# Newton steps of two reciprocal roots moved from VectorE to GpSimd in a hybrid decoder layer

## Chip, cores and metric

One NeuronCore of one Trainium2 chip runs the whole program in one launch. The metric is device time in microseconds, the median of repeated executions; the profile is of one execution.

## What is computed

One layer of a decoder over a prompt of 2048 tokens (16 meta tokens in front) and 8 sample sequences with 8192 cached tokens each. Input rows are normalised, projected once, and feed two groups of four heads: HGRN2 (a gated recurrence) and differential attention. The results are normalised by head, gated, projected by `w_out`, added to the input, and normalised again:

```
def rms_norm(x, w):
    xf = x.astype(F32)
    y = xf * lax.rsqrt(jnp.mean(xf * xf, axis=-1, keepdims=True) + EPS)
    return (y * w.astype(F32)).astype(x.dtype)

xn = rms_norm(h, norm_w[l])
proj = jnp.einsum('btd,de->bte', xn, w_in[l])
...
out = jnp.einsum('bte,ed->btd', jnp.concatenate([y_rec, y_att], axis=-1), w_out[l])
return h + out, S_new, k_new, v_new
...
y_prompt = rms_norm(hp, final_norm_w)[:, N_META:]
```

The change concerns the `rsqrt` of the first `rms_norm` (one number for each of 128 rows of a tile) and that of the last one.

## The kernel before

The program is written by hand, engine by engine, with semaphores; what an engine issues stands in program order. Rows are handled in 16 tiles of 128.

**Attention phase** (about 60 to 1050 us), one pass for each tile `t`, and in it one for each head `h`. TensorE computes scores, transposes the weights and multiplies them with the values; between these it projects the next tile (`project_a`, L413). VectorE takes row maxima of the scores (`row_max`, L1376 and L1378), then ScalarE takes exponents (`exponents`, L1031), for which TensorE waits before it overwrites the score banks (L453, L458). From `t` = 8 on, the keys of a head fall into two pieces. Beside this the cached keys and values of the samples are streamed through: VectorE multiplies keys with the query and sums (`key_slot`, L1357 and L1362), TensorE multiplies values with staged weights (`value_quad`, L516; from `t` = 4 on).

The value pages of this phase are loaded from GpSimd's queue (`value_pages`): page numbers are read into registers (`TENSOR_LOAD`), then four DMAs of 256 KB (L1944) fill `Vt`, which holds just one quad. So the pages of a quad can be asked for once TensorE has used the quad before. There are four quads to a tile. In an ordinary tile the third quad is asked for before the projected values are stored (`v_store`, L1947), and the fourth after it. In an opening tile (`t` % 4 == 0, where a new sample begins) the third quad is asked for after `v_store`, and TensorE wants it at the start of head 3. GpSimd issues, at the end of each tile:

```
if t % 4:
    value_pages(t, 4)
if t + 1 < NT:
    pool.wait_ge(pj_free, pj.done((2, t + 1)))
    v_store(t + 1)
if t % 4 == 0:
    value_pages(t, 4)
value_pages(t, 6)
```

VectorE computes the root of tile `t + 2` at the end of head 2 (`chain_x`, 11 instructions of one element on each of 128 partitions: L1334, L1323, and three times L1325 to L1327) ahead of the row maximum of head 3; the rows are scaled with it in head 3 (`scale_x`, L1346).

**Second phase** (1100 to 1990 us), one pass for each tile (`b_tile`). TensorE projects the tile (L741), builds the recurrence in eight levels (L851) between which it does the output projection of the tile before (L812); VectorE computes the levels' factors and does key slots between. All cached pages of this phase come from SyncE's queue. At the end of a tile VectorE updates the state (L1807), does key slot 7, and computes the root of the finished rows of the tile before and scales them (`final_norm`, 11 instructions and L1718). The next tile begins with key slot 0 (in an opening tile also `d_max`, L1469, `d_max_all` and `d_close`) and `head_norm` (again a root, of four elements, L1665). GpSimd stores the finished rows when `y_out` says so, and loads the rows of the next tile into the same buffer.

**Tail** (1990 to 2113 us): the last 24 rows, the samples' state updates in a loop of eight (`own_key`, L1881, L1890, L935), the last pages of values (half of them from GpSimd's queue), and the last output. `final_norm(NT - 2)` stands ahead of the tail's `d_max`, and `final_norm(NT - 1)` ahead of `own_key(0)`.

## Time and profile before

| | us |
|---|---|
| median of 3 runs (lowest, highest) | 2117.64 (2114.46, 2125.52) |
| profiled execution | 2115.08 |
| its span | 2113.5 |
| TensorE busy | 1931.5, 91% |
| VectorE busy | 1610.6, 76% |
| ScalarE busy | 522.1, 25% |
| GpSimd busy | 232.1, 11% |

The busy shares are of the span. A wait is read from the idle time ahead of an instruction and from what ended it; issuing of DMAs and loading of registers does not count as busy.

### The profile page before, as it was taken

How to read it: one execution, taken by the hardware profiler on the slowest of the kernel's cores; microseconds unless marked ns; L12 is line 12 of the kernel's file. 1: busy time of each engine (PE TensorE's matmuls, PEld its weight loads, DVE VectorE, ACT ScalarE, POOL GpSimd, SP SyncE). 2: the span in 40 equal slices, each digit the busy share in tenths (PEclk: the TensorE clock that was granted, in tenths of full speed). 3: DMA queues.
4: the chain of work that ended last, by engine and by line, in shares of the span. 5: the costliest groups of instructions: out<-in, count | busy, mean ns of one | idle time of the engine just before them, and what ended most of it. 6: DMA issues, size and time to landing. Idle time of an engine off the chain costs nothing.

```text
span 2113.5 us, 31697 instructions
## 1 busy us (share of the span) xinstructions
PE 1931.5 (91%) x9642; PEld 1193.9 (56%) x9642; DVE 1610.6 (76%) x3464; ACT 522.1 (25%) x1290; POOL 232.1 (11%) x448
## 2 busy tenths in 40 slices
PE   7899999988998988987787999999999999999887
PEld 4445445544444454544465777677667777677543
DVE  3688767776777787877758888888889887988853
ACT  2233323333333433433320111111111111111110
POOL 1000122211111111111040000000000000000030
PEclk9999999999899999998898999999999999999978
DMA  6354566644344334355365565555555555555573
GB/s 236 120 165 159 162 199 207 195 142 141 130 150 155 119 115 160 118 191 214 100 205 170 174 194 181 173 185 180 170 190 174 176 183 175 182 187 186 162 240 123
DMA packets 166687, 358.69 MB, mean 170 GB/s; under 512 B 21188, under 2 KB 26068, under 8 KB 166528
## 3 DMA queue, kind: packets, MB, share of 16 engines
q1 hardware_dynamic: 132112, 241.46, 35.3%
q0 software_dynamic: 34416, 115.29, 16.6%
q8 instruction: 78, 1.28, 0.3%
q14 instruction: 81, 0.66, 0.1%
HBM read 324.62 MB, written 32.05 MB: 169 GB/s over the span
## 4 chain that ended last, share of the span: by engine, by line
PE 39%; DVE 9%; ACT 2%; issue 1%; SPq 0%; DMA 0%; DVEq 0%; ACTq 0%
PE PS L741 18%; PE PS L812 9%; PE PD L516 3%; PE PS L851 2%; DVE sc L1362 2%; DVE Kt L1357 2%; PE PO L873 1%; PE PS L935 1%; PE PO L874 1%; PE PS L879 1%; PE PT L756 1%; PE PS L891 1%; DVE Pr L2227 1%; DMA Kt<-in_cache_k_dram 0%; ACT normw L1209 0%
## 5 line engine op out<-in xcount | busy, mean ns | idle before, releaser
L413 PE MATMUL PT<-W,xT 128*128 128x512 f32 x960 | 441.5, 609 | 1.3 <-ACT xT L994 1.3
L1357 DVE TENSOR_TENSOR Kt<-Kt,qb 128x1024 f32<-128x1024 f32 x256 | 311.6, 1217 | 23.3 <-DMA Kt<-in_cache_k_dram 22.6
L1362 DVE TENSOR_REDUCE sc<-Kt 128x16 f32<-128x1024 f32 x256 | 312.1, 1219 | 8.0
L741 PE MATMUL PS<-W,normw 128*128 128x256 f32 x1024 | 304.6, 379 | 0.0
L413 PEld LDWEIGHTS PT<-W,xT 128*128 128x128 f32 x960 | 181.2, 197 | 198.0 <-issue 195.9
L812 PE MATMUL PS<-region 128*128 128x512 f32 x512 | 232.9, 598 | 3.4 <-ACT region L1222 3.4
L741 PEld LDWEIGHTS PS<-W,normw 128*128 128x128 f32 x1024 | 194.6, 190 | 26.4
L1031 ACT ACTIVATE Pr<-PS,negm 128x512 f32<-128x512 f32 (+7 forms) x192 | 165.3, 864 | 169.8 <-DVE negm L1376 152.2
L482 PE MATMUL PO<-region,PTs 128*128 128x128 f32 x1088 | 150.4, 290 | 28.4 <-issue 27.6
L458 PE MATMUL PS<-region,Q 64*128 64x512 f32 (+3 forms) x640 | 152.6, 589 | 14.9 <-ACT Pr L1031 14.9
L482 PEld LDWEIGHTS PO<-region,PTs 128*128 128x128 f32 x1088 | 139.1, 202 | 46.9 <-issue 35.1
L1378 DVE TENSOR_REDUCE negm<-PS 128x1 f32<-128x640 f32 (+3 forms) x64 | 65.3, 1021 | 123.5 <-PE PS L458 123.5
L741 PE MATMUL PS<-W,xbuf 128*128 128x256 f32 x512 | 153.3, 381 | 0.8 <-DVE oX L1650 0.8
L741 PE MATMUL PS<-W,xT 128*128 128x256 f32 x512 | 152.3, 379 | 0.0
L812 PEld LDWEIGHTS PS<-region 128*128 128x128 f32 x512 | 92.8, 191 | 98.0 <-issue 92.4
L1944 POOL DMA_DIRECT2D Vt<-in_cache_v_dram x192 | 103.5, 539 | 349.6 <-PE PD L516 269.7
L1048 ACT ACTIVATE PTs<-PT 128x512 f32<-128x512 f32 (+3 forms) x160 | 85.1, 532 | 211.3 <-PE PT L467 208.1
L467 PEld LDWEIGHTS PT<-ident,Pr 128*128 128x128 f32 x544 | 63.9, 147 | 120.8 <-issue 109.3
L1376 DVE TENSOR_REDUCE negm<-PS 128x1 f32<-128x1024 f32 (+7 forms) x128 | 103.5, 850 | 28.9 <-PE PS L458 28.1
L467 PE MATMUL PT<-ident,Pr 128*128 128x128 f32 x544 | 96.5, 295 | 23.4 <-DVE Pr L1409 21.0
L741 PEld LDWEIGHTS PS<-W,xbuf 128*128 128x128 f32 x512 | 95.1, 190 | 16.8 <-issue 3.4
L741 PEld LDWEIGHTS PS<-W,xT 128*128 128x128 f32 x512 | 96.0, 190 | 12.4
(377 smaller groups left out, 2388.1 us busy)
## 6 DMA issues: line engine op xcount, KB each, us to landing
Kt<-in_cache_k_dram SPq DMA_DIRECT2D x512, 256.0 KB, 3.1
Vt<-in_cache_v_dram POOLq DMA_DIRECT2D x192, 256.0 KB, 4.2
Vt<-in_cache_v_dram SPq DMA_DIRECT2D x136, 256.0 KB, 3.4
PTs<-in_cache_v_dram SPq DMA_DIRECT2D x64, 256.0 KB, 4.6
W<-in_w_in_dram SPq DMA_DIRECT2D x4, 2048.0 KB, 18.8
xT_scratch<-xT POOLq DMA_DIRECT2D x16, 512.0 KB, 6.2
W<-in_w_in_dram POOLq DMA_DIRECT2D x4, 2048.0 KB, 9.9
Pr<-in_cache_v_dram SPq DMA_DIRECT2D x32, 256.0 KB, 4.5
```

The source lines that it names most:

```text
L413: mm = pe.matmul(Pj, xT[:, c, :], W[:, b, c, :], start=(c == 0), stop=(c == DC - 1))
L458: mm = pe.matmul(PS[:, 2 * s + a, 0:n], Q[rows, h, :], KT[rows, h, first + o:first + o + n], start=not ends, stop=True, skip_group_check=ends)
L467: mm = pe.transpose(Pw[:, u:u + P], Pr[:, PLACE[t, h, c][0], o + u:o + u + P], ident[:, :])
L482: mm = pe.matmul(PO[:, h * P:(h + 1) * P], PTs[:, n % 2, u * P:(u + 1) * P], V[:, k + u, h * P:(h + 1) * P], start=(k + u == 0), stop=(k + ...
L741: mm = pe.matmul(PS[:, BANK[b], a], rowsx, W[:, b, c, a], start=(c == 0 and a.start == 0), stop=(c == DC - 1), skip_group_check=True)
L812: mm = pe.matmul(PS[0:rows, b, :], yTs[:, c, 0:rows], Wo[:, c, b * G:(b + 1) * G], start=(c == 0), stop=(c == DC - 1))
L1031: act.activation(Pr[:, PLACE[t, h, c][s], 0:w], pair(s, w), ACT.Exp, bias=negm[:, h % 2, c, s:s + 1], accum_out=total).then_inc(p_done, 1)
L1048: act.activation(PTs[:, n % 2, 0:w], Pw[:, 0:w], ACT.Copy).then_inc(pw_free, 1)
L1357: link(ve.tensor_tensor(kp, kp, qb[:, :].unsqueeze(1).to_broadcast([P, 2, G]), ALU.mult))
L1362: ve.tensor_reduce(sc[:, g % 2, bass.ds(r16, 2), :].rearrange("p a c -> p (a c)"), kp.rearrange("p a (c d) -> p (a c) d", d=64), X, ALU.ad ...
L1376: ve.tensor_reduce(m, pair(s, w), X, ALU.max, negate=True).then_inc(m_done, 1)
L1944: pool.dma_start(Vt[:, u // 2, u % 2, :], vc[bass.ds(page, 1), :, :].rearrange("a t n -> t (a n)")).then_inc(va_load[u // 2], 16)
```

## The change

For 14 tiles of the attention phase (tiles 2 to 15) and for the 16 tiles of finished rows, VectorE makes only the mean and the first guess (`seed`, two instructions), and signals. GpSimd does the three Newton steps in `root`, 12 instructions, each of which waits for the one before by a semaphore. VectorE waits for the root where it scales the rows. The reads move too: `final_norm` of a tile is now done one tile later, after key slot 0 (in an opening tile after `d_close`), ahead of `head_norm`; that of the last tile inside the loop over the samples' states, after its second turn. The roots of tiles 0 and 1, of the samples and of the heads stay as they were.

```
@@ vector
             def chain_x(j):
                 ve.wait_ge(a_ss, j + 2)
-                rsqrt(rsx[:, 0:1], ssx[:, 0:1], 1.0 / D)
+                if j == 1:
+                    rsqrt(rsx[:, 0:1], ssx[:, 0:1], 1.0 / D)
+                else:
+                    seed(0)
+
+            def seed(n):
+                xh = rsg[:, n, 0:1]
+                link(ve.tensor_scalar(xh, ssx[:, n:n + 1], 1.0 / D, EPS, ALU.mult, ALU.add))
+                ve.tensor_scalar(rsx[:, n:n + 1].bitcast(I32), xh.bitcast(I32), -0.5, RSQRT_SEED, ALU.mult, ALU.add).then_inc(seeded[n], 1)
 
             def scale_x(j):
+                if j > 1:
+                    ve.wait_ge(rooted[0], j - 1)
...
+            def final_seed(t):
+                ve.wait_ge(ssH, t + 1)
+                seed(1)
+
             def final_norm(t, rows=P):
-                ve.wait_ge(ssH, t + 1)
-                rsqrt(rs[0:rows, 0:1], ssx[0:rows, 1:2], 1.0 / D)
+                if t < NT:
+                    ve.wait_ge(rooted[1], t + 1)
+                    root = rsx[:, 1:2]
...
                 else:
                     key_slot(it, 0, g)
+                if t > 1:
+                    final_norm(t - 2)
                 if not first:
                     head_norm(ycat[:, 0:G], PO[:, :], ssR, t, gwB, rs, yB)
...
                 key_slot(it, 7, g)
                 if not first:
-                    final_norm(t - 1)
+                    final_seed(t - 1)
...
             d_close(8)
+            final_norm(NT - 2)
             head_norm(ycat[:, 0:G], PO[:, :], ssR, NT, gwB, rs, yB)
...
             add_residual(NT - 1)
-            final_norm(NT - 1)
+            final_seed(NT - 1)
...
                 link(last)
+                if b == 1:
+                    final_norm(NT - 1)
@@ gpsimd
+            def step(ins):
+                nonlocal steps
+                steps += 1
+                ins.then_inc(pool_step, 1)
+                pool.wait_ge(pool_step, steps)
+
+            def root(n, value):
+                pool.wait_ge(seeded[n], value)
+                xh, t, y = rsg[:, n, 0:1], rsg[:, n, 1:2], rsx[:, n:n + 1]
+                for i in range(3):
+                    step(pool.tensor_tensor(t, y, y, ALU.mult))
+                    step(pool.tensor_tensor(t, t, xh, ALU.mult))
+                    step(pool.tensor_scalar(t, t, -0.5, 1.5, ALU.mult, ALU.add))
+                    last = pool.tensor_tensor(y, y, t, ALU.mult)
+                    if i < 2:
+                        step(last)
+                last.then_inc(rooted[n], 1)
...
                     v_store(t + 1)
+                if t + 2 < NT:
+                    root(0, t + 1)
                 if t % 4 == 0:
                     value_pages(t, 4)
                 value_pages(t, 6)
...
                 pool.dma_start(ycat[:, G:D], y_att_dram[t + 1]).then_inc(ya_load, 16)
+                root(1, t + 1)
                 pool.wait_ge(y_out, t + 1)
```

GpSimd in an opening tile of the attention phase (`t` = 4), before. L1947 is the store of the projected values, L1940 the loading of page numbers, L1944 the page DMAs (`Vt`).

```order
L1947 DMA out_dram<-region 128x512
L1940 TENSOR_LOAD in_page_table_dram_ptr
L1940 REGISTER_ALU
L1940 TENSOR_LOAD in_page_table_dram
L1940 ISA x8
L1944 ISA
L1944 DMA Vt<-in_cache_v_dram 128x512
```

The same place in the changed kernel, the last of three equal groups of four steps and what follows it (L1968 and L1972 are the lines L1940 and L1944 of before, `rsg` holds mean and scratch, `rsx` the root).

```order
L1986 TENSOR_TENSOR rsg<-rsx 128x1
L1987 TENSOR_TENSOR rsg<-rsg 128x1
L1988 TENSOR_SCALAR rsg<-rsg 128x1
L1989 TENSOR_TENSOR rsx<-rsx,rsg 128x1
L1968 TENSOR_LOAD in_page_table_dram_ptr
L1968 REGISTER_ALU
L1968 TENSOR_LOAD in_page_table_dram
L1968 ISA x8
L1972 ISA
L1972 DMA Vt<-in_cache_v_dram 128x512
```

Twelve steps now stand between the store and the loading of the page numbers, and the first of them waits for VectorE's seed.

VectorE at the start of an opening tile of the second phase in the changed kernel (L1480 to L1482 are `d_max`, L1695 and L1696 `d_max_all`, L1462 is `d_close`, L1740 scales the finished rows, L1336 begins `head_norm`).

```order
L1480 MEMSET sc 128x8
L1481 TENSOR_SCALAR sc<-sNew,selm 32x8
L1482 TENSOR_REDUCE mpart<-sc 128x8
L1370 TENSOR_TENSOR Kt<-Kt,qb 128x1024
L1375 TENSOR_REDUCE sc<-Kt 128x16
L1695 TENSOR_REDUCE mx<-PT 8x1
L1696 TENSOR_SCALAR mxd<-ident,mx 8x8
L1462 TENSOR_SCALAR tmpD<-PD,coefD,hmask 128x128 x4
L1740 SCALAR_TENSOR_TENSOR region<-region,rsx 128x1024
L1336 TENSOR_SCALAR rsb<-ssO 128x4
```

And before, at the same place: the scaling (L1718) stood ahead of `d_max` (L1467 to L1469), at the end of the 11 instructions of the root.

```order
L1327 SCALAR_TENSOR_TENSOR rsb<-rsb 128x1
L1718 SCALAR_TENSOR_TENSOR region<-region,rsb 128x1024
L1467 MEMSET sc 128x8
L1468 TENSOR_SCALAR sc<-sNew,selm 32x8
L1469 TENSOR_REDUCE mpart<-sc 128x8
```

`d_max` has moved ahead of the scaling.

## Rows read from the trace of the kernel before

**Rows 1.** Windows (us; busy PE, PEld, DVE, ACT, POOL; PEclk, DMA share, GB/s).
```profile
495.00:497.00 2.00, 1.70 (x8) 0.15 (x8) 0.00 (x0) 0.00 (x0) 0.00 (x0) 0.56 0.04 8
...
1150.00:1990.00 840.00, 825.23 (x4057) 585.95 (x4056) 715.82 (x1598) 118.19 (x306) 37.03 (x70) 1.00 0.55 178
...
2046.00:2052.00 6.00, 6.00 (x32) 3.60 (x24) 3.59 (x13) 0.00 (x0) 1.80 (x4) 0.50 0.26 72
```

**Rows 2.** Timeline of VectorE at t = 9 (start us, length us; idle before, releaser).
```profile
565.19 0.15 DVE L1323 TENSOR_SCALAR rsx<-rsb 128x1 int32<-128x1 int32 x1
...
567.13 1.29 DVE L1376 TENSOR_REDUCE negm<-PS 128x1 f32<-128x512 f32 x2
```

**Rows 3.** Timeline of TensorE, first scores of head 3, t = 9 and 13.
```profile
569.35 0.28 PE L453 MATMUL PS<-causal,identb 128*128 128x128 bf16 x2 [1.91 <-ACT Pr L1031]
...
877.56 0.40 PE L453 MATMUL PS<-causal,identb 128*128 128x128 bf16 x2 [2.31 <-ACT Pr L1031]
```

**Rows 4.** Timeline of TensorE, third value quad of the opening tiles 4, 8 and 12.
```profile
268.53 1.05 PE L516 MATMUL PD<-Vt,pst 128*8 128x512 f32 x8 [3.18 <-DMA Vt<-in_cache_v_dram]
...
495.30 1.90 PE L516 MATMUL PD<-Vt,pst 128*8 128x512 f32 x8 [4.45 <-DMA Vt<-in_cache_v_dram]
...
796.63 1.04 PE L516 MATMUL PD<-Vt,pst 128*8 128x512 f32 x8 [1.49 <-DMA Vt<-in_cache_v_dram]
```

**Rows 5.** Timeline of GpSimd in the opening tiles 4, 8 and 12.
```profile
258.51 0.54 POOL L1947 DMA_DIRECT2D out_dram<-region  x1 [8.11 <-ACT region L1006]
...
484.57 0.54 POOL L1947 DMA_DIRECT2D out_dram<-region  x1 [11.62 <-ACT region L1006]
...
786.65 0.54 POOL L1947 DMA_DIRECT2D out_dram<-region  x1 [14.05 <-ACT region L1006]
```

**Rows 6.** Timeline of VectorE, the first guess of the root, t = 8 and 12.
```profile
488.90 0.15 DVE L1323 TENSOR_SCALAR rsx<-rsb 128x1 int32<-128x1 int32 x1
...
792.17 0.15 DVE L1323 TENSOR_SCALAR rsx<-rsb 128x1 int32<-128x1 int32 x1
```

**Rows 7.** Timeline of GpSimd's linked instructions on SBUF, VectorE beside it.
```profile
1089.66 0.40 POOL L2041 TENSOR_SCALAR_AFFINE_SELECT region<-region 128x128 f32<-128x128 f32 x1
...
1094.87 0.24 POOL L2037 TENSOR_SCALAR_AFFINE_SELECT region<-region 128x8 f32<-128x8 f32 x1
1095.17 0.23 POOL L2041 TENSOR_SCALAR_AFFINE_SELECT region<-region 128x8 f32<-128x8 f32 x1
...
1096.59 1.22 DVE L1357 TENSOR_TENSOR Kt<-Kt,qb 128x1024 f32<-128x1024 f32 x1
...
1096.67 1.19 POOL L2041 TENSOR_SCALAR_AFFINE_SELECT region<-region 128x8 f32<-128x8 f32 x1
```

**Rows 8.** DMA issues of the page (KB each, us from issue to landing).
```profile
Vt<-in_cache_v_dram POOLq DMA_DIRECT2D x192, 256.0 KB, 4.2
```

**Rows 9.** Timeline of GpSimd and TensorE, fourth value quad of t = 10.
```profile
636.54 2.30 POOL L1944 DMA_DIRECT2D Vt<-in_cache_v_dram  x4 [2.54 <-issue]
...
652.01 1.04 PE L516 MATMUL PD<-Vt,pst 128*8 128x512 f32 x8
```

**Rows 10.** Timeline of VectorE in an ordinary tile of the second phase.
```profile
1268.86 1.22 DVE L1357 TENSOR_TENSOR Kt<-Kt,qb 128x1024 f32<-128x1024 f32 x1 [0.70 <-DMA Kt<-in_cache_k_dram]
...
1273.23 1.11 DVE L1702 TENSOR_SCALAR region<-region,lbw 128x128 f32<-128x128 f32 x4 [0.57 <-ACT region L1243]
```

**Rows 11.** Timeline of TensorE in the tail.
```profile
2000.32 0.38 PE L767 MATMUL PT<-ident,mpart 128*8 128x128 f32 x1 [5.56 <-DVE mpart L1469]
...
2015.73 0.38 PE L912 MATMUL PS<-region 128*16 128x16 f32 x8 [3.85 <-DVE region L1706]
...
2043.38 2.07 PE L935 MATMUL PS<-Pr,PTs 24*128 24x128 f32 x8 [4.44 <-DVEq L1881]
```

**Rows 12.** Timeline of VectorE in the tail, root and scaling of the last full tile.
```profile
2039.47 0.15 DVE L1334 TENSOR_SCALAR rsb<-ssx 128x1 f32<-128x1 f32 x1 [1.22 <-ACT xT L1226]
...
2041.60 1.29 DVE L1718 SCALAR_TENSOR_TENSOR region<-region,rsb 128x1024 f32<-128x1024 f32 x1
```

More of the change, by code:

```diff
@@ L218, in build @@
         rsx = sb("rsx", [P, 2])
+        rsg = sb("rsg", [P, 2, 2])
         qX = sb("qX", [P, G])
@@ L338, in build @@
         query_st = sem("query_st"); query_in = [sem("query_in_pool"), sem("query_in_sync")]; d_lread = sem("d_lread")
+        seeded = [sem("seeded_x"), sem("seeded_h")]; rooted = [sem("rooted_x"), sem("rooted_h")]; pool_step = sem("pool_step")
         z_ev = sem("z_ev"); z_in = sem("z_in"); kf = sem("kf"); x_lev = sem("x_lev"); a_lev = sem("a_lev"); a_cp = sem("a_cp")
@@ L1713, in add_residual @@
                 ve.tensor_tensor(hv, hv, PS[0:rows, 0:2, :], ALU.add).then_inc(h_add, 1)
+            def final_seed(t):
+                ve.wait_ge(ssH, t + 1)
+                seed(1)
             def final_norm(t, rows=P):
-                ve.wait_ge(ssH, t + 1)
-                rsqrt(rs[0:rows, 0:1], ssx[0:rows, 1:2], 1.0 / D)
-                ve.scalar_tensor_tensor(out=hbuf[0:rows, :], in0=hbuf[0:rows, :], scalar=rs[0:rows, 0:1], in1=fw[0:rows, :],
+                if t < NT:
+                    ve.wait_ge(rooted[1], t + 1)
+                    root = rsx[:, 1:2]
+                else:
+                    ve.wait_ge(ssH, t + 1)
+                    root = rs[0:rows, 0:1]
+                    rsqrt(root, ssx[0:rows, 1:2], 1.0 / D)
+                ve.scalar_tensor_tensor(out=hbuf[0:rows, :], in0=hbuf[0:rows, :], scalar=root, in1=fw[0:rows, :],
                                         op0=ALU.mult, op1=ALU.mult).then_inc(y_out, 1)
@@ L1915, in _ @@
         def _(pool):
+            steps = 0
             pool.memset(ssx[:, :], 0.0).then_inc(made, 1)
@@ L2058, in _ @@
             pool.dma_start(ycat[:, G:D], y_att_dram[1]).then_inc(ya_load, 16)
+            root(1, 1)
             pool.wait_ge(y_out, 1)
@@ L2077, in _ @@
             pool.dma_start(gwX[0:TR, :], gate_dram).then_inc(gx_in, 16)
+            root(1, NT)
             pool.wait_ge(y_out, NT)
```

## The prediction

> **What bounds the kernel.** I read windows over the stages first. In the second phase TensorE is busy 825 of 840 us at a granted clock of 1.00, that is at 2.4 GHz [rows 1], so VectorE's work there costs only where TensorE waits for it. In the attention phase there are holes. Then I went through TensorE's timeline for its waits, and from each back to the engine that ended it. Three kinds of hole touch this change. At head 3 of tiles 9 to 13 TensorE waits for exponents [rows 3], and these wait for a row maximum that stands right behind the root chain on VectorE [rows 2]. At head 3 of the opening tiles 4, 8 and 12 it waits for value pages from GpSimd's queue [rows 4]. In the tail it waits three times for VectorE [rows 11]. Last I read GpSimd's timeline, because that is where the work goes.
>
> **What VectorE saves.** From the end of the first guess (565.34) to the row maximum (567.13) nine Newton instructions take 1.79 us, of which some 0.05 is the usual step to the next instruction; I take 1.74 us [rows 2]. There are 14 such chains in the attention phase and 16 for finished rows, 52 us in all, but most of it is cover.
>
> - Attention, tiles 9, 10, 11 and 13: TensorE's wait of 1.9 to 2.3 us [rows 3] (the first and the last of the four) ends when ScalarE has its exponents, and these come 1.74 us earlier. The rest of the wait remains. Gain 4 x 1.74 = 7.0 us. In tiles 0 to 7 the row maximum waits for scores anyway, and in 8 and 12 the wait for pages is the one that ends last: no gain.
> - Second phase: TensorE has no room, so nothing is gained.
> - Tail: `d_max` no longer stands behind root and scaling, so the wait of 5.56 us shrinks, but the row that decides is the next one, 3.85 us for `forget` [rows 11]; VectorE has the same work ahead of it except the nine steps: 1.7 us. Then `own_key(0)` comes 2.13 + 1.29 - 0.37 = 3.0 us earlier (chain and scaling leave, the two seed instructions stay) [rows 12], out of a wait of 4.44 us [rows 11]: 3.0 us. The scaling is now in the second turn of the loop, where VectorE waits for TensorE. Gain 4.7 us.
>
> **What GpSimd's twelve steps take.** No row of before shows a one-element arithmetic step on GpSimd. The nearest is a linked `affine_select` of 8 elements: 0.24 us, and 0.30 from start to start [rows 7]. From below I bound a step by VectorE's own 0.19 us for the same work [rows 2]; from above by the `affine_select` of 128 elements, 0.40 and some 0.07 for the link, 0.47 [rows 7]. I take 0.30, so a root takes 3.6 us, between 2.3 and 5.6.
>
> The trace shows one thing more: the `affine_select` of 8 elements that starts at 1096.67 takes 1.19 us, and ends with VectorE's key product that began 0.08 us ahead of it [rows 7]. So a step that meets a key product (two inputs in SBUF) can be held for up to 1.2 us.
>
> The Trainium skill has a price that speaks against the move: "GPSIMD Engine Reference", section "Performance versus the Vector engine", gives an elementwise add on GpSimd as 1.96 times that on VectorE, measured at 2048 elements. By it a step would be some 0.38 us and a root 4.6 (an estimate from that page); the sum below would be about 7 us higher. No row here shows a `tensor_tensor` on GpSimd.
>
> **What stands behind the steps on GpSimd's queue.** The loading of page numbers and four page DMAs. They slip by the root's time, and also by the time that GpSimd now waits for the seed:
>
> - Tile 4: the store ends at 259.05 [rows 5], the seed is there by then. Slip 3.6 us.
> - Tile 8: the store ends at 485.11, the seed at 489.05 [rows 5, 6]. Slip 3.9 + 3.6 = 7.5 us.
> - Tile 12: 787.19 and 792.32 [rows 5, 6]. Slip 5.1 + 3.6 = 8.7 us.
>
> TensorE waits there for just these pages [rows 4], so the slip is lost in full: 19.8 us. VectorE and ScalarE wait for the scores that come behind the quad, so they absorb nothing. After the longest of the three waits, 4.45 us in which TensorE did nothing, the quad took 1.90 us in place of 1.05 [rows 4] at a mean granted clock of 0.56, so mostly at 1.2 GHz [rows 1]; tiles 4 and 12 would now show that too, 2 x 0.85 = 1.7 us. Sum 21.5 us.
>
> In the ordinary tiles 5 to 7, 9 to 11 and 13 the fourth quad's pages slip. The tightest is tile 10: the last DMA is issued at some 636.54 + 1.72, lands 4.2 later [rows 8], slips by 4.1 for the seed and 3.6 for the root, so 650.2; TensorE wants it at 652.01 less the 1.74 gained, 650.3 [rows 9]. The others have 1 to 3.5 us more. Cost 0 at 3.6 us, 5 us in all at 5.6.
>
> **Second phase.** The root is now wanted after key slot 0, 2.45 us after the seed. Its first step meets the key product: held 1.2, then 3.6, in all 4.8. VectorE waits 2.35 us, having saved 1.74: 0.6 us later than before. It has 0.70 + 0.57 = 1.27 us of waits for others ahead of the levels [rows 10], which take that up. Cost 0 in the 11 ordinary tiles. In opening tiles `d_max` and `d_close` cover the root. If a root takes over 4.2 us the cover is gone: at 5.6 each of 11 tiles loses 1.4 us, 15 us in all. The stores of finished rows and the loads behind them slip by some 5 us and are not wanted before the end of the tile.
>
> **Sum** against the profiled execution of 2115.1: + 21.5 - 7.0 - 4.7 = + 9.8, 2124.9 us. That execution lies 2.6 below the median of the runs; against the median of 2117.6 the same sum gives 2127.4, which I forecast as 2127. A difference under 0.5% (10.6 us) can hardly be told from none on this kernel.
>
> **Rivals.**
>
> - *Slow steps.* GpSimd takes 0.38 to 0.47 us a step. For it: an engine with software dispatch, by the page named above. Against: the row of 0.30. Price: three more slips of 1.0 to 2.0 us, ordinary tiles 1 to 5, second phase 3 to 15: + 17 to + 36 us, 2135 to 2153.
> - *The tail's clock stays up.* After the wait of 4.44 us [rows 11] the state loop ran at a granted clock of 0.50, 1.2 GHz [rows 1]. If a wait of 1.4 us leaves it at 2.4 GHz, the loop is bound by VectorE and takes some 6 us less: + 4 us, 2121. Against: the matmuls are small ones with 24 rows.
> - *The pages are no new loss, so it is faster.* After the opening tiles' stall TensorE has further holes in the same tile, in which it waits for ScalarE and VectorE. If these engines used the stall to run ahead, those holes would swallow the slip; the gains of 11.7 us would stand alone: 2106. It needs VectorE to have work during the stall. The row maximum behind it depends on scores that TensorE has yet to make, so I think it does not. It decides from the point where VectorE's idle time in these tiles does not grow with TensorE's.
> - *The change does not do what it says.* The order of instructions shows the steps on GpSimd and the nine gone from VectorE; I give this no chance.
>
> **Chances.** The forecast's mechanism with 2.3 to 4.2 us for a root gives + 6 to + 13: 0.60, about 0.32 of it below 10.6 us and 0.28 above. Slow steps 0.18. The tail's clock 0.10. Faster 0.12. Faster by over 0.5%: 0.12; within: 0.32 + 0.10 = 0.42; slower: 0.28 + 0.18 = 0.46. The range of 8 in 10 leaves out most of the faster case and the top of the slow steps: 2110 to 2146.
>
> **What would show it.** In the changed kernel's profile the quads of tiles 4, 8 and 12 should wait some 7, 12 and 10 us for pages, and GpSimd's row of the store be followed by a wait for VectorE of 4 to 5 us in tiles 8 and 12. The waits for exponents in tiles 9, 10, 11 and 13 should be 0.2 to 0.6 us. A root should span 3.6 us. In the second phase the scaling should wait for GpSimd by 2 to 3 us in ordinary tiles, and tiles should be as long as before. The tail should be 4.7 us shorter. I am wrong if the opening tiles are not longer, or if the second phase changes by over 5 us.

## The result and the profile after

| | before | changed |
|---|---|---|
| median of 8 runs each, us | 2114.6 | 2132.0 |
| lowest and highest, us | 2108.6 to 2125.5 | 2130.3 to 2140.9 |
| ratio of the changed kernel to the one before, 95% interval | | 1.0088, 1.0067 to 1.0108 |
| profiled execution, us (span) | 2115.1 (2113.5) | 2140.9 (2139.3) |
| busy TensorE, VectorE, GpSimd in it, us | 1931.5, 1610.6, 232.1 | 1949.2, 1569.5, 318.9 |

The changed kernel takes 0.9% longer, some 17 us by the medians. (The ratio is worked out from all runs, not from the two medians, here and in the table of the experiments; its quotient can differ from that of the medians by up to 0.2%.) The profiled execution of the changed kernel is the longest of its eight, so its 25.8 us over the profile of before are more than the usual difference; a second profiled execution of the same kernel is used beside it below.

The page of the changed kernel, busy times, slices and the granted clock:

```profile
PE 1949.2 (91%) x9642; PEld 1201.2 (56%) x9642; DVE 1569.5 (73%) x3194; ACT 522.4 (24%) x1290; POOL 318.9 (15%) x808
...
PE   7899889987989986988697999999999999999897
...
PEclk9899999998999999998888999999999999999968
```

VectorE has 41 us less to do and GpSimd 87 us more, as the change says. TensorE computes the same and is busy 18 us longer: that is time at a lower granted clock.

TensorE's waits by what ended them, the row of the value pages for the changed kernel (us in total, times, longest):

```profile
PE PD L518 <- DMA Vt<-in_cache_v_dram: 28.7, 5, 11.8
```

and the same row in the kernel before:

```profile
PE PD L516 <- DMA Vt<-in_cache_v_dram: 9.1, 3, 4.5
```

Value pages held TensorE for 9.1 us in three waits before, and for 28.7 in five now. The rows of the timeline, to be laid beside [rows 4]:

```profile
273.05 1.89 PE L518 MATMUL PD<-Vt,pst 128*8 128x512 f32 x8 [6.44 <-DMA Vt<-in_cache_v_dram]
...
508.11 1.90 PE L518 MATMUL PD<-Vt,pst 128*8 128x512 f32 x8 [11.79 <-DMA Vt<-in_cache_v_dram]
...
592.41 1.04 PE L518 MATMUL PD<-Vt,pst 128*8 128x512 f32 x8 [0.88 <-DMA Vt<-in_cache_v_dram]
...
662.39 1.04 PE L518 MATMUL PD<-Vt,pst 128*8 128x512 f32 x8 [0.16 <-DMA Vt<-in_cache_v_dram]
...
815.67 1.90 PE L518 MATMUL PD<-Vt,pst 128*8 128x512 f32 x8 [9.43 <-DMA Vt<-in_cache_v_dram]
...
2108.97 1.89 PE L518 MATMUL PD<-W,pst 128*8 128x512 f32 x8 [3.46 <-DMA W<-in_cache_v_dram]
```

The quads of the opening tiles 4, 8 and 12 wait 6.4, 11.8 and 9.4 us in place of 3.2, 4.5 and 1.5, and each now runs in 1.9 us. Two small waits are new in tiles 9 and 10. The last row is in the tail, where there was no wait for pages before.

GpSimd in tile 8, with the store (compare [rows 5]), the first steps and the page DMAs:

```profile
490.04 0.55 POOL L1995 DMA_DIRECT2D out_dram<-region  x1 [11.62 <-ACT region L1008]
494.61 0.19 POOL L1986 TENSOR_TENSOR rsg<-rsx 128x1 f32<-128x1 f32 x1 [4.02 <-DVE rsx L1352]
494.87 0.19 POOL L1987 TENSOR_TENSOR rsg<-rsg 128x1 f32<-128x1 f32 x1
495.16 0.19 POOL L1988 TENSOR_SCALAR rsg<-rsg 128x1 f32<-128x1 f32 x1
...
497.63 0.19 POOL L1989 TENSOR_TENSOR rsx<-rsx,rsg 128x1 f32<-128x1 f32 x1
500.86 1.15 POOL L1972 DMA_DIRECT2D Vt<-in_cache_v_dram  x2 [3.03 <-issue]
```

The queue stands 4.0 us for VectorE's seed, then computes for 3.2, and only then loads page numbers and issues. From store to first page DMA it is 10.8 us here; in the kernel before it was 3.2 (484.57 to 487.78).

**Where the 25.8 us lie.** The start of the same value quads in both profiles gives a shift of TensorE against the profile of before, and its growth over a stage is what the stage cost. The columns are: up to the first quad of tile 4; tile 4; the third quad of tile 8; from there to tile 12; the third quad of tile 12; the rest of the attention phase; the second phase; the tail. (Between tiles 4 and 8 nothing moved in either of these two; where another kernel moved there, it is counted with tile 4 below.) The second row is the second profiled execution.

| us | to tile 4 | tile 4 | tile 8 | 8 to 11 | tile 12 | 13 to 15 | second phase | tail | all |
|---|---|---|---|---|---|---|---|---|---|
| changed | +1.3 | +4.1 | +8.4 | -2.8 | +10.5 | +0.4 | +0.6 | +3.2 | +25.8 |
| changed, again | +1.4 | +3.9 | +8.7 | -8.9 | +10.2 | +0.2 | +0.2 | +3.5 | +19.3 |
| forecast | 0 | +4.5 | +7.5 | -5.2 | +9.6 | -1.7 | 0 | -4.7 | +9.8 |

(All includes 0.1 between tiles 4 and 8 in the first row; the forecast's own rows: slip plus 0.85 of clock in tiles 4 and 12, and four gains of 1.74.) Single executions differ by some us between tiles 8 and 15, where the granted clock moves: 0.94 from 600 to 1098 us in the profile of before, 0.90 in the changed kernel's, 0.92 in its repeat.

### The profile page after: what moved, and what is told of

The parts are those of the page before. It is cut to its first block, busy times and chain, and to the rows that moved or that the text cites. A ratio compares the mean times of both kernels' runs of the same rounds, so it can differ in the third digit from the quotient of the medians.

```text
span 2139.3 us, 31773 instructions
## 1 busy us (share of the span) xinstructions
PE 1949.2 (91%) x9642; PEld 1201.2 (56%) x9642; DVE 1569.5 (73%) x3194; ACT 522.4 (24%) x1290; POOL 318.9 (15%) x808
## 4 chain that ended last, share of the span: by engine, by line
PE 27%; DVE 16%; issue 3%; DMA 2%; POOL 2%; ACT 1%; SPq 1%; POOLq 0%; DVEq 0%; ACTq 0%
PE PS L814 9%; PE PS L743 8%; DVE Kt L1370 4%; DVE sc L1375 3%; PE PD L518 3%; PE PS L853 2%; DMA Kt<-in_cache_k_dram 2%; PE PS L893 1%; PE PO L875 1%; DVE region L1740 1%; POOL rsg L1986 1%; PE PO L876 1%; PE PS L881 1%; DVE region L1831 1%; PE PS L937 1%
## 5 line engine op out<-in xcount | busy, mean ns | idle before, releaser
L1972 POOL DMA_DIRECT2D Vt<-in_cache_v_dram x192 | 104.1, 542 | 319.1 <-PE PD L518 239.4
L518 PE MATMUL PD<-Vt,pst 128*8 128x512 f32 x656 | 93.6, 644 | 28.7 <-DMA Vt<-in_cache_v_dram 28.7
```

Of the source, the lines that this page charges most:

```text
L518: mm = pe.matmul(PD[32 * j:32 * j + HC, :], pst[:, (2 * s + j) * HC:(2 * s + j + 1) * HC], quad[j], start=False, stop=(s == 6 and it % 4 = ...
L1972: pool.dma_start(Vt[:, u // 2, u % 2, :], vc[bass.ds(page, 1), :, :].rearrange("a t n -> t (a n)")).then_inc(va_load[u // 2], 16)
```

## The experiments

Theory A, the forecast's: the loss is page requests of GpSimd's queue that slipped behind the wait for the seed and the steps. Theory B: the small steps themselves cost, as held steps, a held VectorE or roots read too late, above all in the second phase. Theory C: the clock of TensorE gives or takes the difference. Rival D, in the tail: the late pages there have nothing to do with the store ahead of them. All ratios are to the kernel before, with its runs on the same chip.

| kernel | median, us | before beside it | ratio | 95% interval |
|---|---|---|---|---|
| changed, again | 2127.0 | 2115.6 | 1.0071 | 1.0048 to 1.0094 |
| attention root behind the requests | 2115.9 | 2115.6 | 0.9998 | 0.9981 to 1.0015 |
| attention root only | 2126.4 | 2115.6 | 1.0051 | 1.0032 to 1.0071 |
| finished rows' root only | 2113.9 | 2115.6 | 0.9993 | 0.9980 to 1.0007 |
| root behind, last root by VectorE | 2107.9 | 2115.9 | 0.9961 | 0.9946 to 0.9976 |
| root behind, last store behind | 2106.5 | 2115.9 | 0.9957 | 0.9943 to 0.9971 |
| before, last store behind | 2118.4 | 2115.9 | 1.0005 | 0.9992 to 1.0017 |
| finished rows only, last store behind | 2110.5 | 2115.9 | 0.9978 | 0.9962 to 0.9994 |
| changed, steps doubled | 2229.5 | 2115.8 | 1.0533 | 1.0492 to 1.0575 |
| changed, one step | 2122.0 | 2115.8 | 1.0030 | 1.0013 to 1.0048 |
| both moves, tile 4's root by VectorE | 2102.6 | 2115.8 | 0.9938 | 0.9913 to 0.9963 |
| changed, last store behind | 2124.7 | 2115.8 | 1.0040 | 1.0019 to 1.0062 |

### The changed kernel again

No edit.

> The changed kernel again, beside the three below. All theories: 1.0088 of the kernel before, within its interval of 1.0067 to 1.0108 (about 2133). The trace should show the waits of the value quads for pages in tiles 4, 8 and 12 at 6 to 12 us, where the kernel before waits 3.2, 4.5 and 1.5.

Measured 1.0071, and waits for pages of 6.0, 12.1 and 9.4 us in the three opening tiles, 28.1 in all with two small ones in tiles 9 and 10. By their ratios the two comparisons put the change at 15 to 19 us slower.

### The attention root behind the page requests

In GpSimd's loop over the attention tiles:

```diff
-                if t + 2 < NT:
-                    root(0, t + 1)
                 if t % 4 == 0:
                     value_pages(t, 4)
                 value_pages(t, 6)
+                if t + 2 < NT:
+                    root(0, t + 1)
                 if t == NT - 2:
                     next_weights(2)
```

> The attention root stands in GpSimd's queue behind the page requests of its tile instead of ahead of them; the rest of the change stays. Theory A (the loss is page requests that slipped behind the wait for the seed): the waits of tiles 4, 8 and 12 go back to 3.2, 4.5 and 1.5 us, within 1 us each, the first phase ends no later than before, and the kernel takes 19 to 23 us less than the changed one, about 2108 to 2114. Theory B (the small steps on GpSimd hold VectorE up, or are read too late): the same steps run in the same tiles, so the time stays within 5 us of the changed one. Theory C (TensorE's granted clock): the opening waits would be short again and the time would hardly fall, with the lost time as longer products at the lower clock.

Measured 2115.9, ratio 0.9998: 11 us less than the changed kernel beside it by the medians and 15 by the ratios, with the same 360 small steps. TensorE's row of waits for value pages, and three of its waits in tile 4 and at the first quad of tile 5:

```profile
PE PD L518 <- DMA Vt<-in_cache_v_dram: 10.1, 4, 5.1
```

```profile
267.82 1.04 PE L518 MATMUL PD<-Vt,pst 128*8 128x512 f32 x8 [2.77 <-DMA Vt<-in_cache_v_dram]
...
276.87 1.10 PE L396 MATMUL PT<-ident,U 128*128 128x128 f32 x4 [2.81 <-DVE coefD L1508]
...
293.22 1.04 PE L518 MATMUL PD<-Vt,pst 128*8 128x512 f32 x8 [0.81 <-DMA Vt<-in_cache_v_dram]
```

The waits of tiles 4, 8 and 12 are 2.8, 5.1 and 1.5 us again, so theory A holds for the opening tiles and theory B falls as a cause of the loss there. Theory C falls too: with the waits the time went as well. The time did not fall by the 19 to 23 us that I had expected. By stages this execution has +3.6 in tile 4, +1.7 in tile 8, -6.4 to tile 12, -1.5 in the tail. Tile 4 shows a price of the new place: the seed was there early, but the root now runs from 272.2 to 275.4, VectorE waits for it, and scales the next tile's x at 275.44 where the kernel before did it at 270.30:

```profile
275.44 1.28 DVE L1359 SCALAR_TENSOR_TENSOR U<-xbuf,rsx,normw 128x1024 f32<-128x1024 f32 x1 [9.97 <-POOL rsx L1989]
```

What VectorE has behind it comes late to TensorE, the 2.8 us above. The page wait of 0.8 us at tile 5's first quad is new too; its pages were asked for only when TensorE had used the quad before (284.32), so they did not stand behind the root, and why they came late stays open.

### The attention root only, and the finished rows' root only

The first leaves the attention part of the change and gives the finished rows' root back to VectorE; the second is the reverse. Their cores:

```diff
             def final_norm(t, rows=P):
-                if t < NT:
-                    ve.wait_ge(rooted[1], t + 1)
-                    root = rsx[:, 1:2]
-                else:
-                    ve.wait_ge(ssH, t + 1)
-                    root = rs[0:rows, 0:1]
-                    rsqrt(root, ssx[0:rows, 1:2], 1.0 / D)
+                ve.wait_ge(ssH, t + 1)
+                root = rs[0:rows, 0:1]
+                rsqrt(root, ssx[0:rows, 1:2], 1.0 / D)
```

```diff
             def chain_x(j):
                 ve.wait_ge(a_ss, j + 2)
-                if j == 1:
-                    rsqrt(rsx[:, 0:1], ssx[:, 0:1], 1.0 / D)
-                else:
-                    seed(0)
+                rsqrt(rsx[:, 0:1], ssx[:, 0:1], 1.0 / D)
...
-                if t + 2 < NT:
-                    root(0, t + 1)
```

> The attention root stays moved to GpSimd, the finished rows' root is VectorE's again. Theory A: all of the loss of the opening tiles is there, +15 to +20 us against the kernel before by the end of the first phase, and the tail is as before: 2129 to 2135. If GpSimd's last page requests, which stand behind the wait for the last finished rows, slipped because of the finished rows' root, then in this kernel they are issued as early against the end as before and the waits for d_max (5.6) and own_key (4.4) in the tail are back. Theory B with the second phase as its place: 2114 to 2120.

> The attention root is VectorE's again, the finished rows' root stays moved. Theory A: the waits of tiles 4, 8 and 12 are those of before and the second phase costs nothing; in the tail the 4 to 5 us that VectorE's earlier d_max and own_key give are handed back by the late page requests, so the time is within 3 us of before: 2112 to 2118. Theory B: 8 to 18 us longer than before, spread over the sixteen tiles of the second phase.

Measured 2126.4 and 2113.9. The attention part alone has nearly the whole loss (+4.0, +8.7 and +9.8 us in the three opening tiles; the tail is -0.9, with its waits of 5.57 and 4.44 us for `d_max` and `own_key` back). It came out 3 us below what I had expected; its gains from tile 8 to 11 and in tiles 13 to 15 were 4.9 and 4.8 us, more than the forecast's. The finished part alone costs nothing measurable, which rules out theory B in the second phase. Its tail shows both halves of what theory A said, the smaller waits for `d_max` and `own_key`, and a new one for pages:

```profile
1995.89 0.27 PE L769 MATMUL PT<-ident,mpart 128*8 128x128 f32 x1 [2.51 <-DVE mpart L1477]
...
2035.80 1.15 PE L937 MATMUL PS<-Pr,PTs 24*128 24x128 f32 x8 [2.09 <-DVEq L1901]
...
2081.70 1.90 PE L518 MATMUL PD<-W,pst 128*8 128x512 f32 x8 [4.44 <-DMA W<-in_cache_v_dram]
...
2086.78 8.74 PE L893 MATMUL PS<-region 128*24 128x512 f32 x16
```

Set against [rows 11] the first two waits are 3.1 and 2.4 us shorter. Then the pages come 4.4 us late, and the sixteen products after that take 8.74 us; in the kernel before they took 7.03 and there was no such wait:

```profile
2090.36 7.03 PE L891 MATMUL PS<-region 128*24 128x512 f32 x16
```

### Undoing the tail's new wait in two ways

Both start from the kernel with the attention root behind the requests. The first makes the last tile's root, and the scaling, on VectorE where it was before:

```diff
-            final_seed(NT - 1)
+            ve.wait_ge(ssH, NT)
+            rsqrt(rsx[:, 1:2], ssx[:, 1:2], 1.0 / D)
+            ve.scalar_tensor_tensor(out=hbuf[0:P, :], in0=hbuf[0:P, :], scalar=rsx[:, 1:2], in1=fw[0:P, :],
+                                    op0=ALU.mult, op1=ALU.mult).then_inc(y_out, 1)
...
-                if b == 1:
-                    final_norm(NT - 1)
...
-            root(1, NT)
```

The second leaves VectorE alone and changes GpSimd's order:

```diff
             root(1, NT)
+            for q in range(9, 16, 2):
+                pool.wait_ge(v_used, after(4 * 28 + q - 7, ONE_ON))
+                tail_quad(pool, mybir.EngineType.Pool, q)
             pool.wait_ge(y_out, NT)
...
             load_tail(pool, hbuf, hx_load)
-            for q in range(9, 16, 2):
-                pool.wait_ge(v_used, after(4 * 28 + q - 7, ONE_ON))
-                tail_quad(pool, mybir.EngineType.Pool, q)
```

> The kernel with the attention root behind the page requests, and the last tile's root of the finished rows made and used by VectorE at once, as in the kernel before. Theory A, extended to the tail (GpSimd's store of the last finished rows comes later because VectorE scales them later, and the last value pages stand behind that store): the store moves some 7 us forward, the wait of TensorE for the last pages (3.3 us) is gone, the wait for own_key is back at 4.4 instead of 2.1: about 1 us to 3 us less than with the root behind alone (2115.9), 2112 to 2115. Rival D (the late pages are the value quads' own, since everything ahead of them became 8 us shorter): the wait of 3.3 stays and the time rises by 2.

> The kernel with the attention root behind the page requests, and GpSimd's wait for the last finished rows, their store and the load that follows them behind its last four page quads. Theory A extended: the wait of 3.3 us for pages is gone and the products behind it run 0.5 to 2 us faster, since TensorE did not stand; 3 to 5 us less than 2115.9: 2111 to 2113, ratio to the kernel before 0.997 to 0.999. Rival D: within 1.5 us of 2115.9.

Measured 2107.9 and 2106.5, ratios 0.9961 and 0.9957; both gain more than expected, and both are faster than either kernel of this case. In the second, GpSimd issues its last four pages from 2059.29 and the store after them; in the kernel with the root behind alone the order was store, load, then pages, the last four from 2073.11:

```profile
2059.29 2.30 POOL L372 DMA_DIRECT2D W<-in_cache_v_dram  x4 [3.60 <-issue]
2061.58 0.51 POOL L2136 DMA_DIRECT2D out_dram<-region  x1
```

```profile
2043.84 0.56 POOL L2133 DMA_DIRECT2D out_dram<-region  x1 [3.77 <-DVE region L1740]
...
2050.46 0.50 POOL L376 DMA_DIRECT2D region<-in_x_prompt_dram  x1 [5.53 <-DMA out_dram<-region]
...
2073.11 0.54 POOL L372 DMA_DIRECT2D W<-in_cache_v_dram  x1 [3.73 <-issue]
2074.07 1.71 POOL L372 DMA_DIRECT2D W<-in_cache_v_dram  x3 [0.42 <-issue]
```

TensorE's wait for the last pages is gone in both. The tail, by stages, is 4.5 us shorter than before in the first and 8.2 shorter in the second, against 1.5 with the root behind alone. Beyond the 3.3 us of the wait, the products behind it run at another clock: windows over that stretch show a granted clock of 0.90 in the kernel with the wait (2087 to 2096 us) and 1.00 in the one without (2078 to 2087):

```profile
2087.00:2096.00 9.00, 8.66 (x23) 0.90 0.00 1
```

```profile
2078.00:2087.00 9.00, 8.66 (x25) 1.00 0.00 1
```

Rival D is out: moving the store alone took the wait away. Against the kernel with the root behind alone the medians fell by 8 and 9 us, and the tails of the profiles hold 3.0 and 6.7 of that. The rest shows up in the attention phase, where all three have the same program; whether it is more than the spread between executions stays open.

### The same order in the kernel before, in the finished rows' part, and in the changed kernel

The same diff of GpSimd's order on three kernels: the kernel before (a control), the finished rows' root only, and the changed kernel.

> The kernel before with GpSimd's last store behind its last four page quads, nothing of the change. Theory A extended: the kernel before waits for none of these pages, so the same move is worth nothing there: ratio 0.999 to 1.001. If it gains 3 us or more, what the experiment beside it gains is no debt of the change.

> Only the finished rows' root moved (attention root on VectorE), and GpSimd's last store behind its last page quads. Theory A extended: the 4.4 us wait for pages is gone, the gain at d_max and own_key stays: 4 to 6 us less than with the finished rows' root alone (2113.9): 2108 to 2110, ratio 0.996 to 0.998, faster than both kernels. Rival B (steps on GpSimd cost the second phase something): not under 2112.

> The changed kernel with GpSimd's last store behind its last page quads and nothing else; the attention root stays ahead of its tile's page requests. Theory A extended: the tail's debt (3.85 us of wait for the last pages and 2 to 5 us of slower products behind it) is paid back, the opening tiles' 19 us are not: 5 to 9 us less than the changed kernel beside the same runs (2127 to 2132): 2119 to 2125, ratio 1.002 to 1.005.

Measured 1.0005, 0.9978 (2110.5) and 1.0040 (2124.7). The order is worth nothing to the kernel before, so what it gains elsewhere was a debt of the change. On the finished rows' part it gains 3.4 us by the medians, a little less than expected, and makes it faster than the kernel before with an interval that ends at 0.9994. On the changed kernel it turns a tail of +3.5 us (the repeat) into -5.1, and the ratio goes from 1.0071 to 1.0040 against the repeat; the two were compared on different chips and their intervals meet, so the size is that of the stage, not of the ratios.

### Pricing the steps and the wait apart

Twelve more steps ahead of each root's twelve, which leave the result unchanged:

```diff
                 xh, t, y = rsg[:, n, 0:1], rsg[:, n, 1:2], rsx[:, n:n + 1]
+                for i in range(12):
+                    step(pool.tensor_tensor(t, y, y, ALU.mult))
```

and one step in place of the twelve, which leaves the Newton steps out, so that these roots stay at the first guess:

```diff
-                for i in range(3):
-                    step(pool.tensor_tensor(t, y, y, ALU.mult))
-                    step(pool.tensor_tensor(t, t, xh, ALU.mult))
-                    step(pool.tensor_scalar(t, t, -0.5, 1.5, ALU.mult, ALU.add))
-                    last = pool.tensor_tensor(y, y, t, ALU.mult)
-                    if i < 2:
-                        step(last)
+                last = pool.tensor_tensor(t, y, y, ALU.mult)
```

> The changed kernel with twelve more small steps on GpSimd ahead of each root's twelve (same form, result unchanged): each root is 3.3 us longer. Theory A: the waits for pages in tiles 4, 8 and 12 grow by another 3.3 us each, about 10 us. Second phase: VectorE's wait for the root in an ordinary tile grows from 1.86 to 5.2 us; the spare that hid it was put at 1.27 us beyond the expected wait of 2.35, that is 1.8 beyond the 1.86 measured, so some 1.5 us would come out in each of ten ordinary tiles, 15 us. Together with 3 us in the tail: 2150 to 2160 against 2127 for the changed kernel. If the spare is larger than thought: 2137 to 2142.

> The changed kernel with one small step on GpSimd in place of each root's twelve, so that the roots of the attention tiles and of the finished rows stay at the seed (the Newton steps are left out). It keeps the wait of GpSimd's queue for VectorE's seed and takes the steps away. Theory A: tile 4, whose seed is there when GpSimd comes, goes back to a wait for pages of about 3.2 us; tiles 8 and 12 keep the 4 us that GpSimd waits for the seed and lose the 3.1 us of steps, about 8.7 and 6 us against 12.1 and 9.4: some 9 us less than the changed kernel in all, 2116 to 2120. If the steps were all of the cost, 2106 to 2112; if the wait were all, 2124 to 2128.

With one step: 2122.0, a little above what I had expected. The waits for pages are 5.1, 9.5 and 6.7 us (from 6.0, 12.1 and 9.4), in all 21.2 in place of 28.1 and of 9.1 before. So of 19.0 us more waiting, 6.9 went with eleven of the twelve steps and 12.1 stayed. The rows of GpSimd show how much of the 12.1 is the wait for the seed. In tile 8 (and in tile 12, with 5.22 in place of 4.02):

```profile
486.13 0.55 POOL L1989 DMA_DIRECT2D out_dram<-region  x1 [11.63 <-ACT region L1008]
490.70 0.19 POOL L1985 TENSOR_TENSOR rsg<-rsx 128x1 f32<-128x1 f32 x1 [4.02 <-DVE rsx L1352]
494.56 1.14 POOL L1972 DMA_DIRECT2D Vt<-in_cache_v_dram  x2 [3.68 <-issue]
```

The seed cost 4.0 + 5.2 = 9.2 us, and in tile 4 nothing (0.02). The step that is left took 0.2 us in each of the three tiles. The other 2.3 us are neither: from the end of that step to the first page DMA 3.6, 3.7 and 3.2 us pass, where the kernel before needs 3.1, 2.7 and 2.5 after its store and the changed kernel 2.1, 3.0 and 2.9 after its last step, and in tile 4 the pages also took 1.1 us longer to land. That is why tile 4 did not go back to 3.2 as I had said; what makes the loading slower there stays open. The twelve steps in the changed kernel take 4.25 us in tile 4 (the last one was held, 1.20 us) and 3.2 in tiles 8 and 12, 10.7 in all. So the wait for the seed and the steps cost about the same over the three tiles; in tiles 8 and 12 alone the wait is the larger part.

With the steps doubled: 2229.5, some 70 us above what I had expected. Of it 54 us more than the kernel before are in the attention phase, where doubled roots delay the pages of nearly every tile (waits for value pages of 60.2 us, 11 times). Another 53.3 us are in the second phase, where I had put 15. VectorE's wait for the root is 5.1 us as expected, and what TensorE makes of it stands in one place of each ordinary tile:

```profile
1587.22 1.19 PE L853 MATMUL PS<-Pr 128*128 128x128 f32 x4 [3.44 <-DVE Pr L1802]
1588.20 5.89 PE L814 MATMUL PS<-region 128*128 128x512 f32 x8
```

The same two groups in the changed kernel's repeat:

```profile
1526.04 0.68 PE L853 MATMUL PS<-Pr 128*128 128x128 f32 x4 [0.33 <-DVE Pr L1802]
1526.61 3.70 PE L814 MATMUL PS<-region 128*128 128x512 f32 x8
```

Of the 3.2 us that the root is later, 3.1 arrive at TensorE as a wait (0.33 to 3.44 us), so the spare that I had counted on did not exist. Then 2.2 us come on top, because the eight products behind the wait take 5.89 us in place of 3.70. Windows over this stretch, 22 us each, show what the wait did to the granted clock, 0.84 with steps doubled and 1.00 in the repeat:

```profile
1582.00:1604.00 22.00, 18.56 (x72) 9.46 (x71) 16.91 (x37) 2.53 (x5) 0.58 (x1) 0.84 0.54 181
```

```profile
1518.00:1540.00 22.00, 21.67 (x96) 13.41 (x98) 19.65 (x45) 2.58 (x5) 0.58 (x1) 1.00 0.66 216
```

3.1 + 0.5 + 2.2 = 5.8 us at this place (the 0.5 is the group with the wait, 1.19 for 0.68), and the eleven ordinary tiles grew by 3 to 6 us each. Theory B was wrong for this change and would be right at double its size.

### Both moves, and tile 4's root left on VectorE

On top of the kernel with both requests moved, the one attention root that was the debt in tile 4 goes back to VectorE (the edit against the changed kernel, without the move of the last store, which is as above):

```diff
-                if j == 1:
+                if j in (1, 6):
                     rsqrt(rsx[:, 0:1], ssx[:, 0:1], 1.0 / D)
...
-                if j > 1:
-                    ve.wait_ge(rooted[0], j - 1)
+                if j > 1 and j != 6:
+                    ve.wait_ge(rooted[0], j - 1 if j < 6 else j - 2)
...
-                if t + 2 < NT:
-                    root(0, t + 1)
                 if t % 4 == 0:
                     value_pages(t, 4)
                 value_pages(t, 6)
+                if t + 2 < NT and t != 4:
+                    root(0, t + 1 if t < 4 else t)
```

> The kernel with both requests moved (attention root behind the page requests, last store behind the last page quads), and the one attention root that is made in tile 4 given back to VectorE. In tile 4 the root behind the requests ends so late that TensorE waited 2.8 us for decay coefficients of VectorE, and 0.8 to 1.9 us for pages after it. Theory A: both waits go, 2 to 5 us less than 2106.5: 2102 to 2105, ratio 0.993 to 0.995. Rival C (what is gained early is taken back by the granted clock): 2105 to 2108.

Measured 2102.6, ratio 0.9938 (0.9913 to 0.9963): as expected: the fastest here, 13 us less than the kernel before and some 24 to 29 less than the changed one. Its interval meets that of the kernel without this edit (0.9943 to 0.9971), so what this edit adds is shown by the stage, not by the ratio. Its tile 4 is 2.9 us shorter than in the profile of before where the kernel without this edit was 5.0 longer, and the waits for value pages are back to three:

```profile
PE PD L518 <- DMA Vt<-in_cache_v_dram: 8.5, 3, 4.3
```

## Why the prediction was right, and where it was not

The forecast was 2127, and the runs gave 2132.0 and 2127.0 in two comparisons, inside the range. That the second is the very number is in part luck. The forecast is 9.8 us of change on a base of 2117.6, the median of three runs; eight and more runs of the kernel before gave 2114.6 to 2115.9, and the change was 15 to 19 us. Base and change were off in opposite directions. In the repeat's profile the sum is 9.5 us short (19.3 against 9.8), and 8.2 of that is the tail. By its own steps:

- **Steps on GpSimd.** Taken as 0.30 us from start to start and 3.6 for a root. Measured 0.19 us each and 0.27 from start to start, 3.2 for a root in which no step is held (the rows of tile 8 above) and about 4.1 to 4.3 where one is, as in tile 4 and the ordinary tiles of the second phase. The estimate from the Trainium skill's ratio in "GPSIMD Engine Reference", "Performance versus the Vector engine" (0.38 a step) did not hold for one element on each partition: the ratio from start to start is 0.27 to 0.19, or 1.4. Some steps were held, as foreseen: 16 of the 360 took 0.87 to 1.26 us, 11 of them in the second phase right behind the seed, beside a key product:

```profile
1220.25 1.10 POOL L1986 TENSOR_TENSOR rsg<-rsx 128x1 f32<-128x1 f32 x1 [27.18 <-DVE rsx L1352]
...
1224.41 1.29 DVE L1740 SCALAR_TENSOR_TENSOR region<-region,rsx 128x1024 f32<-128x1024 f32 x1 [1.86 <-POOL rsx L1989]
```

- **Slips in the opening tiles.** 3.6, 7.5 and 8.7 us forecast. From store to first page DMA the changed kernel (the repeat in tile 4) takes 6.8, 10.8 and 11.8 us, the kernel before 3.6, 3.2 and 3.1: slips of 3.2, 7.6 and 8.8. TensorE's waits grew by 3.3, 7.3 and 7.9. This step was right in mechanism and size, and moving the root behind the requests took these waits away. The split between the two causes was right as well: 9.0 us forecast for the seed and 10.8 for the steps, against 9.2 and 10.7 in GpSimd's rows. Taking eleven steps away gave back only 6.9, for the reasons given there.
- **The clock after a longer wait.** 1.7 us forecast, and the quads of tiles 4 and 12 do take 1.9 us. It was too little: the opening tiles grew by 23.0 us in the profile, 18.5 of it waits. In tile 4 the cost is even masked. The profile of before has a granted clock of 0.57 from 271.4 to 277.6 us, while four executions of kernels with the same order in that tile (finished rows only, with and without the move of the store, the kernel before with it, and the last one above) come through tile 4 about 3 us faster than that profile, at a granted clock of 1.00, though TensorE waited as long for the pages (2.8 to 3.3 us). The change costs tile 4 about 7 us against those.
- **Exponents.** Forecast -7.0; the waits in tiles 9, 10, 11 and 13 fell from 1.9 to 2.3 us to nothing in the first two, 0.24 and 0.44, a little lower than said. The last of them:

```profile
898.90 0.28 PE L455 MATMUL PS<-causal,identb 128*128 128x128 bf16 x2 [0.44 <-ACT Pr L1033]
```

  What reached the end of the phase (tile 8's third quad to tile 12, and tiles 13 to 15) was between -2.4 and -11.2 us over the four executions with this part in its first place.
- **Tile 10 and its neighbours.** Forecast 0, with a margin of 0.1 us in tile 10. The waits are 0.88 us in tile 9 and 0.16 in tile 10. The margin was that thin, and tile 9 was thinner than I had put it.
- **Second phase.** Forecast 0, measured +0.6 and +0.2. VectorE waits 1.86 us for the root, where 2.35 was forecast. The result was right with a wrong reason behind it: the 1.27 us of waits that I took as a spare are no spare for the levels, as the doubled steps show. It came out at nothing because VectorE is only 0.1 us later than before (1.86 less the 1.74 saved), and because TensorE had a wait of 0.3 us one group further on, which the new wait for VectorE replaces. One ordinary tile, before and in the changed kernel:

```profile
1225.53 0.68 PE L851 MATMUL PS<-Pr 128*128 128x128 f32 x4
1226.53 3.70 PE L812 MATMUL PS<-region 128*128 128x512 f32 x8 [0.32 <-ACT region L1222]
```

```profile
1247.97 0.68 PE L853 MATMUL PS<-Pr 128*128 128x128 f32 x4 [0.21 <-DVE Pr L1802]
1248.67 3.70 PE L814 MATMUL PS<-region 128*128 128x512 f32 x8
```

- **Tail.** Forecast -4.7, measured +3.2 and +3.5: this is the step that failed. The gains themselves came: the waits for `d_max` and `own_key` shrank from 5.56 and 4.44 to 2.51 and 2.09 [rows 11], and TensorE's shift against the profile of before fell from 22.6 to 18.4 us over them, a gain of 4.2. Then 7.4 us were lost behind them. What the sum left out is that GpSimd's last four page quads stand behind its store of the last full tile, so that the later scaling by VectorE delays them. I had said of these stores that they "are not wanted before the end of the tile", which is true in the sixteen tiles and false behind them. The store is 27 us later in the profile where TensorE is 18 us later, before and in the changed kernel:

```profile
2043.17 0.52 POOL L2080 DMA_DIRECT2D out_dram<-region  x1 [5.07 <-DVE region L1718]
```

```profile
2070.16 0.56 POOL L2133 DMA_DIRECT2D out_dram<-region  x1 [5.49 <-DVE region L1740]
```

  TensorE waited 3.5 us for the pages. The quad then took 1.89 us where one takes 1.04 at full clock, two products behind it 1.90 in place of 1.04, and the next sixteen 9.12 in place of 7.03, at a granted clock of 0.69 (2112 to 2122 us). That is 7.3 of the 7.4.

The rivals: the steps were not slow. "The pages are no new loss" is refuted by the stages: the opening tiles grew by more than the waits did, so nothing behind the waits took them up. The tail's clock did not stay up: only the first eight products of the state loop are faster (1.15 us against 2.07), the groups behind them take 1.9 to 2.1 us as before at a granted clock of 0.50, so 0.9 us of the 6 came.

## What to carry to other kernels

Before moving work to an engine that is mostly idle, ask what stands behind it on that queue and what it must wait for there: here, in two of three tiles, a wait of 4 to 5 us for an input cost more than the 3.2 us of work, and the requests behind both paid for it. The same move, placed behind the requests of its tile and with the late store behind the last page requests, made the kernel 0.4% faster in place of 0.7 to 0.9% slower, and 0.6% with the one root left at home whose reader could not wait. When work is called hidden, double it once on the chip: that shows how thick the cover is. Here there was next to none.

## What the runs showed of the hardware

- A one-element step on GpSimd takes 0.19 us, and 0.27 from start to start where each waits for the one before by a semaphore; on VectorE these are 0.15 and 0.19. A root's steps take 3.2 us there against 1.8; of the difference some 0.8 us are the twelve instructions in place of nine, the rest is the step itself.
- A wait of TensorE costs more than itself. After 3.4 us of waiting in a stretch that else had a granted clock of 1.00, eight products took 5.89 us in place of 3.70, where they had come behind a wait of 0.33 us. A wait longer by 3.1 us cost 5.8. It is not so in every execution: in tile 4 TensorE waited 3.2 us in the profile of before, and from 271.4 to 277.6 us the granted clock was 0.57; after 2.8 to 3.3 us in the same place four other executions stayed at 1.00.
- From the start of GpSimd's store to its next page DMA 3.1 to 3.6 us pass in the opening tiles of the kernel before, with nothing but the loading of page numbers between them.
- A GpSimd step of one element that meets VectorE's key product is held: 1.1 us in place of 0.19 in the eleven ordinary tiles of the second phase.
